# Stick-breaking attention: high and low weights go one after the other into the same output columns

**Profiler page.** The page is one execution under the profiler, slowest core; times in us unless marked ns, Lnnn a source line. Parts: engine busy times, 40 slices in busy tenths (PEclk is TensorE's granted clock), DMA queues, the critical chain, the costliest instruction groups (busy, mean ns, idle before and its releaser), DMA issues. The chain is left out here.

```text
span 891.8 us, 13501 instructions; the slowest of 8 cores (878.8 to 891.8 us)
## 1 busy us (share of the span) xinstructions
PE 730.7 (82%) x4082; PEld 623.3 (70%) x4082; DVE 544.0 (61%) x810; ACT 394.2 (44%) x660; POOL 316.8 (36%) x214
## 2 busy tenths in 40 slices
PE   0479899999999996765687776999683998999992
PEld 0368778878878874664565565887662987999992
DVE  4979775784775654444599994776557263333326
ACT  2454251242134133443576653666533454555540
POOL 0535140121014025330395550332267593444420
PEclk9999999999999997687799988999895999999997
DMA  8965787879779477756999526360396445556501
GB/s 258 319 186 173 228 259 189 198 247 231 170 212 259 119 191 238 249 178 238 264 292 305 190 95 236 114 218 2 114 291 207 143 128 175 187 179 196 177 1 47
DMA packets 86295, 171.75 MB, mean 193 GB/s; under 512 B 4112, under 2 KB 51120, under 8 KB 83056
## 3 DMA queue, kind: packets, MB, share of 16 engines
q1 hardware_dynamic: 86224, 170.88, 63.4%
HBM read 129.71 MB, written 41.16 MB: 192 GB/s over the span
## 5 line engine op out<-in xcount | busy, mean ns | idle before, releaser
L1756 POOL TENSOR_TENSOR f_up_l<-f_up_raw,f_up_h 128x2048 fp32r<-128x2048 f32 x16 | 76.3, 4770 | 90.6 <-ACT f_up_h L1710 90.6
L1832 DVE TENSOR_TENSOR f_a_l<-f_act,f_a_h 128x256 fp32r<-128x256 f32 x32 | 29.4, 920 | 85.0 <-ACT f_a_h L1744 84.9
L105 PE MATMUL f_ps_u<-r_wk,f_up_h 128*128 128x256 f32 x256 | 73.4, 287 | 0.1
L106 PE MATMUL f_ps_u<-r_wk,f_up_l 128*128 128x256 f32 x256 | 73.2, 286 | 0.0
L107 PE MATMUL f_ps_u<-r_wk,f_up_h 128*128 128x256 f32 x256 | 73.2, 286 | 0.0
L1795 DVE TENSOR_TENSOR f_down_l<-r_down_raw,f_down_h 128x2048 fp32r<-128x2048 f32 x18 | 47.5, 2640 | 37.9 <-ACT f_down_h L1715 37.9
L105 PE MATMUL a_ps<-a_h_h,a_wk_h 128*128 128x512 f32 (+1 forms) x160 | 60.3, 377 | 5.6 <-POOL r_hq L757 4.6
L757 POOL TENSOR_TENSOR r_hq<-a_h_f,a_h_h 128x512 fp32r<-128x512 f32 (+1 forms) x32 | 36.3, 1147 | 80.3 <-ACT a_h_h L651 80.2
L106 PE MATMUL a_ps<-a_h_h,a_wk_l 128*128 128x512 f32 (+1 forms) x160 | 60.1, 376 | 0.0
L107 PE MATMUL a_ps<-r_hq,a_wk_h 128*128 128x512 f32 (+1 forms) x160 | 60.0, 375 | 0.0
L757 POOL TENSOR_TENSOR k_lat_l<-a_h_f,k_lat_h 128x512 fp32r<-128x512 f32 (+1 forms) x11 | 12.3, 1137 | 132.4 <-ACT k_lat_h L651 132.4
(11 more groups left out here) (294 smaller groups left out, 2190.1 us busy)
## 6 DMA issues: line engine op xcount, KB each, us to landing
k_scratch<-k_keys SPq DMA_DIRECT2D x32, 512.0 KB, 5.0
a_raw<-ada_later SPq DMA_DIRECT2D x32, 512.0 KB, 5.4
v_scratch<-k_vals SPq DMA_DIRECT2D x32, 512.0 KB, 4.9
l_vpair<-v_scratch SPq DMA_DIRECT2D x8, 2048.0 KB, 10.8
f_up_raw<-w_up SPq DMA_DIRECT2D x16, 1024.0 KB, 6.3
r_down_raw<-w_down SPq DMA_DIRECT2D x16, 1024.0 KB, 5.2
a_x<-x SPq DMA_DIRECT2D x16, 512.0 KB, 9.6
b_ada<-ada_first SPq DMA_DIRECT2D x8, 1024.0 KB, 16.2
```

What stands on the lines that cost most here:

```text
L105: pe.matmul(out, wh, xh, start=first, stop=False)
L106: pe.matmul(out, wl, xh, start=False, stop=False)
L1756: nc.gpsimd.tensor_tensor(up_l[:, i % SLOTS, :, :], up_raw[:, i % SLOTS, :, :], up_h[:, i % SLOTS, :, :].bitcast(F32), ALU.subtract).then_ ...
L1832: nc.vector.tensor_tensor(a_l[:, f % 3, :], act2[:, f % 2, :], a_h[:, f % 3, :].bitcast(F32), ALU.subtract).then_inc(al_made, 1)
```

**Starting point.**

| | before |
|---|---|
| median of 3 runs | 890.35 us (889.97 to 893.87) |
| profiled execution | 893.32 us |
| its span on the slowest core | 891.8 us (all cores 878.8 to 891.8) |
| stick-breaking stage, about 440 to 538 us; busy in 440 to 540 us | PE 76.04, DVE 93.74, ACT 63.29, POOL 65.27 us |
| scan (L1217), left_a, mean | 1607 ns |
| low part (L1221), mean | 660 ns |
| product with values (L1310), 128x256, x128 | 24.8 us |
| ScalarE's copy (L1185), 64x512, mean | 596 ns |

**Task.**

```python
z = jnp.einsum('bqhd,bkhd->bhqk', q_blk, k_pre).astype(jnp.float32) * (SB_HEAD_DIM ** -0.5)
...
log_keep = jnp.where(strict, jax.nn.log_sigmoid(-z), 0.0)
log_later = lax.cumsum(log_keep, axis=3, reverse=True) - log_keep
w = jnp.where(strict, jnp.exp(jax.nn.log_sigmoid(z) + log_later), 0.0)
return jnp.einsum('bhqk,bkhd->bqhd', w.astype(v_pre.dtype), v_pre)
```

**Change tried.** For each block of 128 keys the product with the values is made twice, once with the high weights and once with the low ones, both accumulated in the same output columns. The output of a head has 256 columns instead of 512. ScalarE's copy has 256 columns, and one addition of 64x256 from PSUM takes the place of one of 64x512 from PSUM and one of 64x256 in SBUF.

```diff
-        y_low = s.sb("y_low", [HD, 2, 2, P])
-        y_sum = s.sb("y_sum", [HD, 2, 2, P])
+        y_low = s.sb("y_low", [HD, 2, P])
...
-        ps_y = s.psum("ps_y", [P, 2, 2, 2, P])
+        ps_y = s.psum("ps_y", [P, 2, 4, P])
...
-                    at_least(act, y_sum_made, h)
-                    nc.scalar.activation(y_low[:, :, :, :], ps_y[HD:P, h % 2, :, :, :], ACT.Copy).then_inc(y_low_made, 1)
+                    at_least(act, y_made, h)
+                    nc.scalar.activation(y_low[:, :, :], ps_y[HD:P, h % 2, 0:2, :], ACT.Copy).then_inc(y_low_made, 1)
...
-                    nc.vector.tensor_tensor(y_sum[:, :, :, :], ps_y[0:HD, h % 2, :, :, :], y_low[:, :, :, :], ALU.add).then_inc(y_sum_made, 1)
-                    dve.wait_ge(y_sum_made, h + 1)
                     to = R["y"][(h % 2) * HD:(h % 2 + 1) * HD, h // 2, :].rearrange("p (a b) -> p a b", a=2)
-                    nc.vector.tensor_tensor(to, y_sum[:, :, 0, :], y_sum[:, :, 1, :], ALU.add).then_inc(y_made, 1)
+                    nc.vector.tensor_tensor(to, ps_y[0:HD, h % 2, 0:2, :], y_low[:, :, :], ALU.add).then_inc(y_made, 1)
...
                 for b in range(4):
-                    weights = split[:, n % SPLIT_RING, b, :, :]
-                    if kind == X:
-                        pe.matmul(out[:, 1, :, 0:HALF], value(12 + b), weights[:, :, 0:HALF], start=False, stop=False, skip_group_check=True)
-                        mm = pe.matmul(out[:, 0, :, HALF:P], value(4 + b), weights[:, :, HALF:P], start=False, stop=False, skip_group_check=True)
-                    else:
-                        tile, j = (0, 0) if kind == B else (1, kind)
-                        mm = pe.matmul(out[:, tile, :, :], value(4 * j + b), weights, start=False, stop=kind == B and b == 3, skip_group_check=True)
+                    for part in range(2):
+                        weights = split[:, n % SPLIT_RING, b, part, :]
+                        if kind == X:
+                            pe.matmul(out[:, 1, 0:HALF], value(12 + b), weights[:, 0:HALF], start=False, stop=False, skip_group_check=True)
+                            mm = pe.matmul(out[:, 0, HALF:P], value(4 + b), weights[:, HALF:P], start=False, stop=False, skip_group_check=True)
+                        else:
+                            tile, j = (0, 0) if kind == B else (1, kind)
+                            mm = pe.matmul(out[:, tile, :], value(4 * j + b), weights, start=False, stop=kind == B and b == 3 and part == 1, skip_group_check=True)
```

More of the change, by code:

```diff
@@ L1097, in phase_stick_breaking @@
         w_made, turned, high_made, low_made, pv_done = (s.sem(n) for n in ("w_made", "turned", "high_made", "low_made", "pv_done"))
-        y_low_made, y_sum_made, y_made = s.sem("y_low_made"), s.sem("y_sum_made"), s.sem("y_made")
+        y_low_made, y_made = s.sem("y_low_made"), s.sem("y_made")
         wo_loaded = s.sem("wo_loaded")
@@ L1293, in values @@
                 pe.wait_ge(low_made, n + 1)
-                out = ps_y[:, h % 2, :, :, :]
+                out = ps_y[:, h % 2, :, :]
                 if kind == X:
@@ L1314, in warm @@
                 for _ in range(count):
-                    pe.matmul(ps_y[:, 1, 0, :, :], zeros[:, 0:P], zeros[:, 0:2 * P], start=True, stop=True, skip_group_check=True)
+                    pe.matmul(ps_y[:, 1, 0:2, :], zeros[:, 0:P], zeros[:, 0:2 * P], start=True, stop=True, skip_group_check=True)
             pe.wait_ge(zeros_made, 1)
```

**After the run.** Change in run time: +0.48%.

The changed kernel takes 895.44 us (median of 20 runs) against 891.34 us for the kernel before (20 runs). In some executions, and in nearly all of those made for the experiments, the four cores of one die are granted a lower clock and are slower: the ratio of the executions without that is 1.0048, with a 95% interval of 1.0025 to 1.0070, and the experiments are read on the other die. So the change costs half a per cent, about 4 us. The profiled execution took 892.39 us, its span on the slowest core is 890.9 us.

What follows compares the result with a forecast made beforehand. VectorE was taken to set the pace, with TensorE nearly full as second limit. 3 to 5 us of VectorE's 9 us saving, less about 2 us at the stage's end, gave about -2 us: 888.5 us, range 883.5 to 895.

Steps and rivals of the forecast that it cites:

- VectorE sets the pace: Where the change acts, near the stage's start: VectorE is busy 14.90 us of 15, TensorE 13.03 with its granted clock full.
- VectorE saves 1.2 us a head, 9 us in all: Additions after each head: 64x512 (0.67 us) removed, 64x256 (0.93) becomes one from PSUM (0.42); about 9 us in eight heads.
- 3 to 5 us of that survive TensorE's extra work: Whole stage: TensorE nearly fills up and becomes the second limit, leaving 3 to 5 us of VectorE's 9 us saving.
- TensorE gets 18 us more against 22 us of idle time: Products with the values: 2.2 us a head more, 18 us in all; TensorE idle 22 us of the stage's 98.
- The crossing unit's products go from 0.9 to about 1.4 us, between no gain and a half: Crossing unit of each head: its 8 products, doubled in number at half the columns, go from 0.9 to about 1.4 us.
- About 2 us more at the end of the stage: Stage's end, clock down: twelve products take 3.03 us; doubled in number at some 0.2 each, about 2 us more, bare.
- The way to the other side, 895 us because TensorE's queue waits for split weights: TensorE's in-order queue can't use its idle time; half of 18 us shows against a saving of 4: 895 us; slower, 0.27.

**Why the prediction was wrong.**

The prediction named 888.5 us, about 2 us less than before, from a range of 883.5 to 895; the kernel takes 895.44 us, half a per cent more than before.

**The main cause.** The change makes TensorE late once per head, and that one late step throws VectorE and GpSimd into a pattern in which VectorE's scans take 1.9 to 2.2 us instead of 1.3 to 1.8. The crossing unit's products went from 8 to 16, and from 0.9 to 1.8 us in one step. The scores behind them come late, VectorE waits, GpSimd works off its backlog, and from then on each of its 1.09 us multiplies begins soon after a scan has ended and the next scan runs beside it. The kernel before is in this pattern in every second head; the changed one enters it in the second to fourth head and stays in it to the end, since with VectorE's two additions it also lost what brings the short scans back (below). So the 9 us that VectorE was to save don't appear, and the stage grows from 104.05 to 108.3 us, 2.1 us of it before the last unit's first sigmoid and 1.7 behind it. Four runs show the cause. With ScalarE's smaller copy and VectorE's single addition alone, and the products as before, the stage fell from 104.05 to 91.1 us and the scans stayed short. With the whole change but the crossing units' old 8 products it was 91.7 us on five of eight cores, while with the old products everywhere but in the crossing units it was 105.15 us, though that takes twice as much work from TensorE. In that run, and on the three other cores of the one before it, a head within the long scans mostly took 12.6 to 13.1 us, as in the changed kernel, though TensorE had less to do. And with all products of the change but a multiply on GpSimd of half the length, the stage was 94.1 us instead of 108.3.

**VectorE sets the pace: right, but not by its work alone.** It is busy for 14.9 of 15 us before, and for 14.1 and 14.9 of 15 in two stretches of the changed kernel; what fills it is in part the longer scan.

**VectorE saves 1.2 us a head, 9 us in all: the size was right for the instructions.** 670 and 927 ns became 414, which is 1.18 us a head. The effect of removing them alone was 13 us of stage, as the scans became short too.

**3 to 5 us of that survive TensorE's extra work: this is the step that failed.** The prediction treated the two engines as loads that compete: TensorE gets 18 us more against 22 us of idle time, so part of the saving is lost. (On the core with the longest span the stage was 104 us long and not 98, with 24 us of idle time.) The load itself takes little. With all products and GpSimd's multiply of half the length, which keeps the scans at 1.3 to 1.75 us, a head takes 11.2 us, against 10.5 us with the old products and the single addition: 0.7 us a head, 4 us from first to last sigmoid (82.6 against 78.6), so that 10 of the 13 us of stage were left. That run's shorter multiply may help in other ways too, so the 10 us are an upper estimate for the change itself. What took the rest is a duration that the prediction held fixed. It took the scans as they were, 1.61 us on average, and the busy 14.9 us of 15 as work. But that mean is of two patterns, and the busy time holds time in which one engine waits for another in the middle of an instruction: the same scan takes 1.28 us at its shortest and 2.21 at its longest. The signs were in the trace of before: the addition of 64x256 in SBUF took 927 ns on average and 420 at the end of the stage, and in the same stretch GpSimd's multiply of 128x512 took 1.51 us on average after the scans of `left_a` and 1.09 us in the crossing units.

**The crossing unit's products go from 0.9 to about 1.4 us, between no gain and a half: mis-sized.** Products of 64 columns follow each other every 0.11 us, just like those of 128 and 256; sixteen take 1.8 us. In the changed kernel's timeline on core 1:

```profile
473.14 0.19 PEld L1305 LDWEIGHTS s_ps_y<-s_split,l_vpair 128*128 128x128 f32 x1
...
473.25 0.19 PEld L1304 LDWEIGHTS s_ps_y<-s_split,l_vpair 128*128 128x128 f32 x1
...
479.36 0.97 PEld L1308 LDWEIGHTS s_ps_y<-s_split,l_vpair 128*128 128x128 f32 x8
```

Two loads before products of 64 columns start 0.11 us apart, and eight before products of 128 columns take 0.97 us, which is (0.97 - 0.19) / 7 = 0.11 us each. So it is the number of products, each with its load of weights, that counts here, and not the columns, and the sum on TensorE is 8 x (16 + 8) x 0.11 = 21 us, not 18. The Trainium skill, in "TensorE: Matmul & The Clock Gate", section "LDWEIGHTS (loading the stationary operand)", puts a load at its columns over 1.2, which for 128 columns is an estimate of 107 ns; the distance from one load to the next in the trace agrees, with 0.11 us, while a single load is recorded with 0.19 us. What mattered was less the sum than that 0.9 us of it fall into one step.

**About 2 us more at the end of the stage: right in kind, on the small side.** The last products took 5.24 us instead of 3.03. The whole end went from 15.8 to 17.5 us in the median but to 20 us on three cores; with the last four units' products at 256 columns, as before, and the rest as changed it was 13.3 us. The granted clock over the end goes with it: 20 us at 0.59 to 0.60, 13.4 us at 0.96.

**The way to the other side, 895 us because TensorE's queue waits for split weights:** its time was met, its reason not. From 430 to 525 us on core 1, TensorE waits less for split weights than before the change: 1.0 us before the products of the whole units and 3.0 us before the zeros that open a head, against 6.9 and 2.1 us. It is the first sigmoids of the units that wait for TensorE, 25.8 us in that stretch against 10.5.

**What the additions do beyond their own time.** The kernel before falls back to short scans in every second head, the changed one never. With both additions put back beside the doubled products the alternation is there again, 11.2 and 13.5 us a head, and first to last sigmoid takes 88.7 us, against 90.3 in the changed kernel: with the doubled products, leaving out the additions makes that part longer. That the additions bring the short scans back is shown by this; how they do it is argued. At such places the trace of the kernel before on core 1 has 0.67 us of addition from PSUM and 0.42 or 0.64 us of the one in SBUF ahead of a scan of 1.27 us. They hold VectorE back once per head, which may let GpSimd finish before the next scan starts.

**What to carry to other kernels.**

Where two engines share a resource, don't take an instruction's mean duration as fixed: look at its separate durations in order of time. If they fall into two groups, the kernel has two patterns, and the question to a change is which of them it leads to; one late step can cost more than its length because it changes the pattern for good. Before splitting a product into narrower ones, look in the trace whether the distance from one product to the next gets shorter with the columns (here it stayed 0.11 us from 256 down to 64), and count products if it does not. Look also at the step in which they bunch up, not at the engine's total idle time.

**What the runs showed of the hardware that was not expected.**

A scan with both inputs in SBUF and a GpSimd multiply of 128x512 from SBUF slow each other, and who started first decides who pays. With GpSimd behind, its multiply starts inside a scan and takes 2.0 us (all multiplies of `left_a` 1.7 on average in the kernel with the single addition alone), and the next scan, which starts near the multiply's end, takes 1.46. With GpSimd up to date the multiply takes 1.09 and the scan 2.21, if both start together, or 1.93, if the multiply began 0.24 us before. A scan with nothing beside it takes 1.28 us, and so does one that starts 0.10 us ahead of a multiply; that multiply then takes 2.07. A subtraction that reads one operand from PSUM takes 0.65 to 0.69 us, beside a multiply or not. The Trainium skill, in "SBUF — State Buffer", section "Who interferes with whom", says that a VectorE instruction with two SBUF inputs contends with a GpSimd instruction that reads SBUF, and that the order of issue decides who blocks; the traces agree on both. The same page of the Trainium skill, in section "SBUF: two separate sides", has the one that starts later block for the whole of the other's instruction, which by the timeline's lengths would make the scan 1.28 + 1.09 = 2.37 us, an estimate; measured are 2.21 us, so the measured wait is a little shorter than the multiply's recorded length.

TensorE's granted clock fell to 1.2 GHz for 3 to 4 us between the first and the last sigmoid, once or twice on every core of the changed kernel. On core 1 one such fall comes at 475.2 us, after 2.0 us of zeros and sixteen narrow products in a row; TensorE had been idle for 0.5 us ahead of them and was busy from then on. The same products stand in every head, mostly without a fall. The kernel before has a fall in the middle on one core of eight, about 7 us long, and the kernel with half the narrow products on none once the clock had risen after the stage's start. Within the long scans such a fall cost nothing that shows: the head with the fall on core 1 took 12.6 us, and the same head 12.5 or 12.6 on the other cores, without one. In the kernel before it did: the head with the fall took 15.3 us on that core and 13.3 on six others.
